# Sixteen low parts of split weights move from GpSimd to VectorE in a retention and MLP layer

## What was changed

GpSimd's list of units, its helper and its five calls are gone. VectorE makes the low part of every unit, in the order of the stream. The MLP's third unit gets a call of its own on VectorE, ahead of the second normalization's output; all other moved units fall into calls that were there and skipped them. One semaphore counts all split units in place of two.

```diff
-LOW_POOL = [("w", W_Q + i) for i in (3, 6)] + [("w", W_G + i) for i in (2, 5, 8, 11, 14)]
-LOW_POOL += [("w", W_V + i) for i in (2, 4, 6, 8, 10)] + [("w", W_OUT + i) for i in (1, 4, 8)]
-LOW_POOL += [("w", W_MLP + 2)]
-def lows_made(unit):
-    return sum((x in LOW_POOL) == (unit in LOW_POOL) for x in SPLIT_UNITS[:SPLIT_INDEX[unit] + 1])
...
-        hi_made, split, unit_used = sem("hi_made"), [sem("split_dve"), sem("split_pool")], sem("unit_used")
+        hi_made, split, unit_used = sem("hi_made"), sem("split"), sem("unit_used")
...
         def split_done(unit):
-            return split[unit in LOW_POOL], lows_made(unit)
+            return split, through(unit)
...
-            def pool_lows(first, end):
-                for unit in LOW_POOL:
-                    if first <= unit[1] < end:
-                        s = SPLIT_INDEX[unit]
-                        pool.wait_ge(hi_made, s + 1)
-                        pool.tensor_tensor(split_part(s, 1), staged_unit(POS[unit]), split_part(s, 0).bitcast(F32), ALU.subtract)\
-                            .then_inc(split[1], 1)
...
-                if n == 6:
-                    pool_lows(W_Q, W_Q + 4)
-                if n == 7:
-                    pool_lows(W_Q + 4, W_G)
...
-            pool_lows(W_G, W_V)
-            pool_lows(W_V, W_OUT)
...
             for h in range(HEADS):
-                if h == 2:
-                    pool_lows(W_OUT, W_OUT + 3)
...
-            pool_lows(W_OUT + 3, W_MLP)
...
-            pool_lows(W_MLP, N_WEIGHTS)
...
             def split_lo(unit):
-                if unit in LOW_POOL:
-                    return
...
-                    low(split_part(s, 1), staged_unit(p), split_part(s, 0)).then_inc(split[0], 1)
+                    low(split_part(s, 1), staged_unit(p), split_part(s, 0)).then_inc(split, 1)
...
             v.tensor_tensor(shifts[:, 1, :], bank[SH2_BANK][:, 0:KT], adab[SH2], ALU.add).then_inc(mods2_done, 1)
-            weights_lo(W_MLP + 1, 1)
+            weights_lo(W_MLP + 1, 2)
```

More of the change, by code:

```diff
@@ L777, in split_lo @@
                     v.scalar_tensor_tensor(split_part(s, 1), staged_unit(p), rcol[:, i:i + 1], split_part(s, 0).bitcast(F32),
-                                           ALU.mult, ALU.subtract).then_inc(split[0], 1)
+                                           ALU.mult, ALU.subtract).then_inc(split, 1)
                 elif unit[1] < W_Q:
@@ L784, in split_lo @@
                                                       ALU.mult, ALU.subtract)
-                    last.then_inc(split[0], 1)
+                    last.then_inc(split, 1)
                 else:
-                    low(split_part(s, 1), staged_unit(p), split_part(s, 0)).then_inc(split[0], 1)
+                    low(split_part(s, 1), staged_unit(p), split_part(s, 0)).then_inc(split, 1)
             def weights_lo(first, count):
```

## The computation

```python
cond = jax.nn.silu(c)
sh1, sc1, gt1, sh2, sc2, gt2 = split(cond @ ada_w + ada_b, 6)
h = rms_norm(x, norm_mix_g) * (1.0 + sc1) + sh1
q, k, v, g = split(h @ w_in)                    # w_in: 1024 x 6144, 4 heads
o = retention_scan(rotate(q), rotate(k) * DK ** -0.5, v)
x = x + (1.0 + gt1) * ((silu(g) * rms_norm(o)) @ w_out)          # w_out: 2048 x 1024
h = rms_norm(x, norm_mlp_g) * (1.0 + sc2) + sh2
x = x + (1.0 + gt2) * (square(relu(h @ mlp_w1)) @ mlp_w2)        # 1024 x 4096, 4096 x 1024
return rms_norm(x, final_norm_g)
```

## Baseline

| | |
|---|---|
| time, median of 3 runs | 419.16 us (417.16 to 433.52) |
| span of the profiled execution, slowest core | 432.4 us; the run of 433.52 us is the one that fits it |
| spans of the 8 cores in it | 407.2 to 432.4 us |
| granted TensorE clock, core 3 (407.2 us), core 5 (432.4 us) | 0.972, 0.895 |
| busy on core 5: TensorE, VectorE, ScalarE, GpSimd | 380.8, 339.1, 226.6, 119.8 us |
| DMA | 104.51 MB, mean 242 GB/s |
| VectorE low parts of weights, `L767`, from `stage` | 47, 69.1 us, mean 1493 ns |
| the same from `mlp_stage` | 31, 36.1 us, mean 1220 ns |
| GpSimd low parts, `L477`, from `stage` | 8, 21.7 us, mean 2718 ns |

### Profiler output for the unedited kernel

How to read it: one execution, slowest core, us unless ns; L and a number is a source line. 1 busy time by engine, 2 the same in 40 slices (tenths; PEclk the granted TensorE clock), 3 DMA queues, 4 the chain that set the end, 5 groups by cost and what they waited for, 6 DMA issues and landing times.

```text
span 432.4 us, 4715 instructions; the slowest of 8 cores (407.2 to 432.4 us)
## 1 busy us (share of the span) xinstructions
PE 380.8 (88%) x1656; PEld 312.6 (72%) x1656; DVE 339.1 (78%) x408; ACT 226.6 (52%) x330; POOL 119.8 (28%) x91
## 2 busy tenths in 40 slices
PE   0368799999898396999999999999969999999993
PEld 0366588888686274779788888788758888888882
DVE  3799956698969999776899179889488776787764
ACT  1598223114224433845621189676388785966842
POOL 0337430073775995420000227332120000000000
PEclk9979899999899978999999998888868888888888
DMA  7998791322899289899699935899999999997001
GB/s 201 332 328 262 238 307 46 97 71 79 249 308 312 101 244 311 248 331 329 206 294 332 348 107 195 255 327 308 332 336 318 326 331 330 320 319 240 2 0 49
DMA packets 29052, 104.51 MB, mean 242 GB/s; under 512 B 3490, under 2 KB 3618, under 8 KB 28900
## 3 DMA queue, kind: packets, MB, share of 16 engines
q1 hardware_dynamic: 28516, 102.83, 73.7%
q0 software_dynamic: 368, 1.31, 1.0%
q10 hardware_dynamic: 144, 0.07, 0.1%
HBM read 103.67 MB, written 0.52 MB: 241 GB/s over the span
## 4 chain that ended last, share of the span: by engine, by line
PE 32%; issue 30%; DVE 24%; DMA 8%; ACT 3%; POOL 1%; SPq 1%; POOLq 0%; DVEq 0%; ACTq 0%
PE bank L1154 9%; PE bank L1156 8%; PE bank L1155 8%; DVE wsplit L767 8%; DMA stage<-mod_in 5%; PE bank L1339 3%; DMA stage<-xtok_in 3%; DVE gt_sum L897 2%; DVE mod_rows L827 2%; DVE krot L924 1%; DVE scratch L926 1%; DVE scratch L927 1%; DVE krot L925 1%; DVE wsplit L782 1%; DVE key_bias_row L842 1%
## 5 line engine op out<-in xcount | busy, mean ns | idle before, releaser
L541 ACT ACTIVATE wsplit<-stage 128x1024 fp32r<-128x1024 f32 x55 | 57.2, 1057 | 44.0 <-PE bank L1156 26.3
L767 DVE TENSOR_TENSOR wsplit<-stage,wsplit 128x1024 fp32r<-128x1024 f32 x47 | 69.1, 1493 | 10.8 <-ACT wsplit L541 10.7
L1154 PE MATMUL bank<-xt,wsplit 128*128 128x512 f32 x128 | 53.0, 414 | 6.1 <-DVE wsplit L782 2.7
L1155 PE MATMUL bank<-xt,wsplit 128*128 128x512 f32 x128 | 51.5, 402 | 0.0
L1156 PE MATMUL bank<-xt,wsplit 128*128 128x512 f32 x128 | 51.4, 402 | 0.0
L767 DVE TENSOR_TENSOR wsplit<-mlp_stage,wsplit 128x1024 fp32r<-128x1024 f32 x31 | 36.1, 1220 | 7.5 <-ACT wsplit L541 7.5
L477 POOL TENSOR_TENSOR wsplit<-stage,wsplit 128x1024 fp32r<-128x1024 f32 x8 | 21.7, 2718 | 66.5 <-ACT wsplit L541 66.5
L448 POOL TENSOR_TENSOR x_sq<-x_sq,power 128x1 f32<-128x1 f32 x2 | 2.0, 1009 | 127.7 <-DVE x_sq L1086 127.7
L1154 PEld LDWEIGHTS bank<-xt,wsplit 128*128 128x128 f32 x128 | 25.0, 196 | 12.7 <-DVE wsplit L782 3.2
L1154 PE MATMUL bank<-wsplit,h_own 128*128 128x512 f32 x48 | 21.4, 446 | 13.1 <-POOL wsplit L477 6.9
L541 ACT ACTIVATE wsplit<-mlp_stage 128x1024 fp32r<-128x1024 f32 x32 | 32.0, 1052 | 1.7 <-PE bank L1156 1.7
(11 more groups left out here) (196 smaller groups left out, 927.8 us busy)
## 6 DMA issues: line engine op xcount, KB each, us to landing
stage<-weights_in SPq DMA_DIRECT2D x60, 512.0 KB, 9.2
stage<-mod_in SPq DMA_DIRECT2D x34, 512.0 KB, 7.1
mlp_stage<-weights_in SPq DMA_DIRECT2D x32, 512.0 KB, 7.8
rows_stage<-weights_in SPq DMA_DIRECT2D x15, 512.0 KB, 8.2
stage<-xtok_in SPq DMA_DIRECT2D x9, 512.0 KB, 13.7
zt_stage<-weights_in SPq DMA_DIRECT2D x8, 512.0 KB, 10.9
x_stage<-weights_in SPq DMA_DIRECT2D x7, 512.0 KB, 11.3
zt_stage<-mod_in SPq DMA_DIRECT2D x6, 512.0 KB, 13.5
```

The lines of the kernel that those rows point to most:

```text
L541: act.activation(split_part(s, 0), staged_unit(p), ACT.Copy).then_inc(hi_made, 1)
L767: return v.tensor_tensor(into, value, high.bitcast(F32), ALU.subtract)
L1154: mm(into, stationary(0), moving(0), start=start, stop=False)
L1155: mm(into, stationary(0), moving(1), start=False, stop=False)
```

## Measured

The kernel now needs 1.4% less time.

The changed kernel takes 412.51 us (median of 4 runs, 411.49 to 419.07) against 418.69 us for the one before (4 runs). The ratio, 0.9858 with a 95% interval of 0.9831 to 0.9886, leaves out one execution of each kernel (433.52 and 419.07 us, the two that were profiled), in which some cores were granted a lower clock. That is 5.9 us faster (418.7 x 0.0142), and the gain is clear of the noise.

What follows compares the result with a forecast made beforehand. TensorE was taken to bound most of the stretch, fed by VectorE. From 419.2 us, 3.6 us of net blocking gain and 1.2 us of wait were subtracted, giving 414.4 us, between 407.5 and 420.5.

Steps and rivals of the forecast that it cites:

- The net gain from blocking: Query and gate stage: VectorE loses 9.7 us beside GpSimd's subtractions, making five units itself costs 6.1 us; net gain 3.6 us.
- The wait for the fourth query unit: TensorE's longest wait for GpSimd, 4.2 us, goes as the unit is made right behind the third; 1.2 us counted.
- Stages behind should be about even: Behind 190 us: blocking loss is near the cost of the unit and TensorE has enough units ahead, so no gain.
- 8.6 us is about the most that can come back there: TensorE's idle time between 138 and 184 us: 4.7 us waiting for GpSimd's subtractions and 3.9 us for VectorE.
- The slower way out: Moved units ran beside PSUM-reading rows or idle time; seven cost 8.5 us, about 428 us; slower by over 2%: 0.06.

## Review

### Why the prediction was right, and which of its terms were not

**The main cause.** The kernel became faster because GpSimd's subtractions had stopped VectorE for longer than VectorE needs to do them. The stage of the query and gate products runs from TensorE's first query matmul to its first score matmul, and VectorE's busy time nearly fills it: on core 1 49.3 us of 51.1 before and 45.5 of 47.9 after, with 42 and 49 instructions. Seven subtractions of 1.15 us came in and 11.9 us of standing still went. This stage gave 3.9 us of the 5.9 (median of eight cores; 3.2 between cores at a like clock), the stages behind it 1.2 to 1.7.

It was tested. With VectorE making everything and GpSimd subtracting beside it in buffers of its own, for nobody, the stage took 56.0 us instead of 47.9. With the seven query and gate units alone put back on GpSimd, it took 51.1 us, at the same levels as before the change, and the kernel was still 0.6% faster than the one before (ratio 0.9937, 0.9906 to 0.9968).

The SBUF — State Buffer page of the Trainium skill, in the section "Who interferes with whom", says that a VectorE instruction with two SBUF inputs contends with a GpSimd instruction that reads SBUF; its "Summary: rules for kernel authors" says that the second one to issue blocks fully until the first has finished. The traces agree: a 1.2 us subtraction took up to 3.4 us, and its excess ends where GpSimd's instruction does. Core 3 of the kernel before, VectorE and then GpSimd:

```profile
171.86 3.41 DVE L767 TENSOR_TENSOR wsplit<-stage,wsplit 128x1024 fp32r<-128x1024 f32 x1
```

```profile
171.28 2.90 POOL L477 TENSOR_TENSOR wsplit<-stage,wsplit 128x1024 fp32r<-128x1024 f32 x1 [0.43 <-ACT wsplit L541]
```

GpSimd's ends at 174.2 us, and VectorE's 1.1 us later.

**The net gain from blocking, forecast at 3.6 us: right in kind, and in size by errors that offset.** The prediction compared blocked rows of core 3 (2.59, 3.20, 3.41, 7.75 us for three) with a free one (1.21) and charged VectorE 1.21 us for each unit taken over: 9.7 less 6.1 us. On core 1 busy time fell by 3.8 us, but as 11.9 less 8.1. All seven units of the stage count, not five. VectorE's rotary steps between SBUF buffers stood still too (2.4 and 2.6 us where 0.4 is free), and so did two more low parts (4.57 us for both). Against that, some 2 of the 7.75 us were spent behind GpSimd's rotary work, which the change leaves in place. On core 3 itself VectorE's busy time fell by 6.3 us, from 46.6 to 40.3, and the stage by 5.6.

**The wait for the fourth query unit, forecast at 1.2 us more: the step that missed.** TensorE's longest wait was 4.2 us for GpSimd there, and the prediction took 1 to 2 us for its removal, on top of the blocking. With the two query units alone put back on GpSimd, TensorE waited 6.9 us for GpSimd on core 1, 5.0 of them at once, and the stage was only 0.6 us longer than with them on VectorE, blocking included. As VectorE sets the stage, a wait that goes at its head comes back as a wait for VectorE further on: TensorE waited 12.4 us in all with these two units on GpSimd and 12.3 us, 8.9 of them for VectorE, with all units on VectorE.

**"Stages behind should be about even": wrong by 1.2 to 1.7 us.** Values and output became 0.6 and 1.1 us shorter, the first MLP block perhaps 0.5 (at a granted clock of 0.93 against 0.91, so this may be the clock), and only the stage of row sums and scores times tokens 0.5 us longer. With the nine value, output and MLP units alone back on GpSimd, the old lengths of 43.5, 25.8 and 34.5 us came back, so these units cause it; by what waits isn't shown, and for the MLP block no run tests it. Blocking is seen there too, at a tiny VectorE instruction of eight columns in the output stage on core 1, before and after the change; it ends where GpSimd's low part does, which is shown last:

```profile
288.73 0.99 DVE L1069 TENSOR_TENSOR gains<-gains,gain 128x8 f32<-128x8 f32 x1
```

```profile
285.97 0.17 DVE L1037 TENSOR_TENSOR gains<-gains,gain 128x8 f32<-128x8 f32 x1
```

```profile
287.16 2.54 POOL L477 TENSOR_TENSOR wsplit<-stage,wsplit 128x1024 fp32r<-128x1024 f32 x1 [1.95 <-ACT wsplit L541]
```

The two misses are near in size and opposite in sign (1.2 us too much, 1.2 to 1.7 too little), so 414.4 us came out close to 412.5 partly by luck.

**"8.6 us is about the most that can come back there": about right, but not a bound.** It was TensorE's waits on core 3. With the sixteen low parts made by no engine the stage took 43.4 us, 8.4 below the 51.8 of before. But on core 5 the change itself took it from 52.7 to 42.8 us, 9.9 less.

**The slower way out, 428 us:** it needed the units to have run beside VectorE work that reads PSUM, or beside idle time. Such work isn't slowed (0.73 us beside a GpSimd instruction or without one), that much was right; but most of VectorE's time in the stage goes to instructions that read only SBUF, and the stage became shorter on every core.

### What to carry to other kernels

Before work is handed to GpSimd, or left there, price it on VectorE too: compare the same VectorE instruction with and without a GpSimd one beside it. If the excess is over what the instruction costs on VectorE itself (here 1.4 to 2.2 us against 1.2), taking the work back is a gain, even where VectorE is the engine that sets the stage. Busy time alone misleads here, as it counts the standing still. And a long wait that names one engine is not yet a gain: ask which engine's busy time fills the stage, since a wait ahead of it only moves.

### What the runs showed that was not expected

The blocking goes both ways, and who comes first decides a core's stage. GpSimd still has the last part of the key rotation, which takes 1.3 us alone. On core 3 after the change VectorE got in first at 141.3 us, and GpSimd stood behind its runs of three and of five subtractions:

```profile
140.09 1.30 POOL L475 TENSOR_TENSOR krot<-krot,scratch 128x512 f32<-128x512 f32 x1
141.47 4.49 POOL L474 TENSOR_TENSOR krot<-krot,scratch 128x512 f32<-128x512 f32 x1
...
151.72 6.32 POOL L474 TENSOR_TENSOR krot<-krot,scratch 128x512 f32<-128x512 f32 x1
158.00 1.29 POOL L475 TENSOR_TENSOR krot<-krot,scratch 128x512 f32<-128x512 f32 x1
```

On core 1 GpSimd was in first, the two took turns, and the same VectorE instructions, 3.47 and 5.74 us on core 3, took 6.57 and 8.59. VectorE and then GpSimd:

```profile
142.06 6.57 DVE L737 TENSOR_TENSOR wsplit<-stage,wsplit 128x1024 fp32r<-128x1024 f32 x3
148.56 0.73 DVE L892 SCALAR_TENSOR_TENSOR krot<-bank,key_bias,trig 128x512 f32<-128x512 f32 x1
...
154.97 8.59 DVE L737 TENSOR_TENSOR wsplit<-stage,wsplit 128x1024 fp32r<-128x1024 f32 x5
```

```profile
140.83 2.27 POOL L475 TENSOR_TENSOR krot<-krot,scratch 128x512 f32<-128x512 f32 x1
143.05 2.27 POOL L474 TENSOR_TENSOR krot<-krot,scratch 128x512 f32<-128x512 f32 x1
145.28 2.27 POOL L475 TENSOR_TENSOR krot<-krot,scratch 128x512 f32<-128x512 f32 x1
...
156.51 1.48 POOL L474 TENSOR_TENSOR krot<-krot,scratch 128x512 f32<-128x512 f32 x1
157.95 2.25 POOL L475 TENSOR_TENSOR krot<-krot,scratch 128x512 f32<-128x512 f32 x1
```

The excess is 3.1 + 2.9 = 6.0 us, near the 5.1 us between the two levels of the stage, 42.8 us on cores 3 and 5 and 47.9 on cores 0, 1 and 2 (46.9 to 48.8 on the others). With the nine later units back on GpSimd both levels are seen again, 42.9 us on three cores and 47.8 or 47.9 on five. So GpSimd's rotary work costs about 5 us where it wins, more than the whole stage gained in the median. That is read from the traces; a kernel without it wasn't tried. The instruction at 148.56 us, which reads PSUM, takes 0.73 us on either core.
